# Weight slots that hold one expert's whole matrix in place of half a matrix of both experts of a pair

## The chip, the cores and the metric

The kernel runs on one NeuronCore of a Trainium2 chip. The metric is device microseconds (us) from the start to the end of one execution. Its engines are named as the profile names them: PE (matrix multiply), PEld (weight load of PE), DVE (vector), ACT (scalar), POOL and SP (here it only issues DMAs). All DMAs are moved by the core's 16 DMA engines.

## What is computed

The program is one layer of a streaming encoder for 512 prompt rows and 32 sample rows of width 1024. Attention, a short convolution and an output projection come first; then a hierarchical mixture of experts, which is the part that the change touches. Each row picks one of 8 groups and in it two of 8 experts, so two of 64. Each expert has a gate and an up matrix (1024 x 512) and a down matrix (512 x 1024), all in float32:

```
def expert_block(args):
    xb, e = args
    return (jax.nn.silu(xb @ w_gate[e]) * (xb @ w_up[e])) @ w_down[e]
```

The 64 experts have 64 x 3 x 2 MB = 384 MB (403 million bytes) of weights, and every one of them is read in each execution.

## The kernel before

The engines run separate instruction streams, written out by hand and joined by semaphores; each engine takes its instructions strictly in the written order. Nothing is moved by a scheduler.

**Pairs and blocks.** Experts are taken in 32 pairs (`NPAIR`). One pass over a pair's weights is a block: up to 64 rows of the first expert and up to 64 of the second, side by side in 128 columns of `xT`. Where an expert has more than 64 rows, the pair has another block with the same weights; the routing stage computes on the chip how many blocks there are and which pair each belongs to, and puts this into the table `oinfo`. In the matmuls of a block the two experts (`e` = 0, 1) alternate, each on its own half of the 128 output partitions.

**Slots.** `ws` has 6 slots of 128 partitions x 4096 float32 = 2 MB. A pair's weights fill all six. Before the change slots 0 and 2 hold the first and second half (in the contraction) of both experts' gate, 1 and 3 those of up, and 4 and 5 those of down (`pair_src`, lines 286 to 289). In memory a partition's share of one expert's matrix is 16 KB in one piece; a slot takes 8 KB of it from each of the two experts.

**PE, one block (`block_of_pair`, lines 857 to 883).** It waits for slot 0 and does 8 matmuls with it, then the same for slots 1, 2 and 3 (line 869); each slot is given back (`slot_used`) after its own 8. Then it transposes the next block's rows (line 846), then the hidden rows (line 853), then waits for slot 4 and does 8 matmuls, and for slot 5 and 8 more (line 880). The trace has two records for each of these float32 matmuls, so 16 a slot.

**SP (lines 433 to 438).** For each next pair and each slot in order 0 to 5 it waits until the last block of the pair now in the slot has given the slot back, and issues the load:

```
with sp.Fori(0, NPAIR - 1) as i:
    done = sp.value_load(oinfo[0:1, bass.ds(O_END + i, 1)], min_val=1, max_val=NBLK)
    for s in range(6):
        sp.wait_ge(slot_used[s], done)
        sp.dma_start(ws2[s], pair_src[s](i + 1)).then_inc(slot_ld[s], 16)
```

The first pair's six loads are issued ahead of the mixture stage, at lines 423 (slot 0), 428 (slots 2 and 5) and 431 (slots 1, 3 and 4), as soon as what lay in those slots has been used.

**ACT and DVE.** ACT makes silu of the gate product (line 1077) when slot 2 is given back, and copies half of the next block's transposed rows and half of the output; DVE multiplies with the up product (line 1394), copies the transposed hidden rows (line 1397) and the other half of the output (line 1400). POOL gathers a block's rows two blocks ahead and scatters its output rows, with small DMAs on a queue of its own.

Of the kernel before, what the change touches and what calls it, by code (L numbers as in the profile page):

```python
# [16 lines left out]
P = 128  # L17
D = 1024
KT8 = D // P
# [29 lines left out]
CAP = 64  # L49
# [34 lines left out]
def encoder_step(nc, ins, outs):  # L84
    g = ins
    y_p, y_s, nk_p, nv_p, ncv_p, nk_s, nv_s, ncv_s = outs
    with ExitStack() as ctx:
# [32 lines left out]
        ws = sb("ws", [P, 6, 4096])  # L120
# [88 lines left out]
        def route(n):  # L209
# [52 lines left out]
        xT = region(o + 2 * D, D).rearrange("p (k n) -> p k n", k=KT8)  # L262
# [3 lines left out]
        hTm = region(o + 8 * D, DE).rearrange("p (k n) -> p k n", k=4)  # L266
# [8 lines left out]
        ps = ctx.enter_context(nc.psum_tensor("ps", [P, 8, 512], F32))  # L275
# [2 lines left out]
        w_in = g["w_in"][0].rearrange("(k p) c -> p k c", p=P)  # L278
        w_ada = g["w_ada"][0].rearrange("(k p) c -> p k c", p=P)
        w_out = g["w_out"][0].rearrange("(k p) c -> p k c", p=P)  # L280
        wg2 = g["w_gate"][0].rearrange("(q e) (p k) n -> q p e (k n)", e=2, p=P)
        wu2 = g["w_up"][0].rearrange("(q e) (p k) n -> q p e (k n)", e=2, p=P)
        wd2 = g["w_down"][0].rearrange("(q e) (p k) n -> q p e (k n)", e=2, p=P)
        x_rows = [g["x_prompt"][0, P * t:P * t + P, :] for t in range(4)] + [g["x_sample"][0]]
        y_rows = [y_p[0, P * t:P * t + P, :] for t in range(4)] + [y_s[0]]
        pair_src = [lambda q: wg2[q, :, :, 0:2048], lambda q: wu2[q, :, :, 0:2048],
                    lambda q: wg2[q, :, :, 2048:4096], lambda q: wu2[q, :, :, 2048:4096],
                    lambda q: wd2[q, :, :, 0:2048], lambda q: wd2[q, :, :, 2048:4096]]
        ws2 = [ws[:, i, :].rearrange("p (e n) -> p e n", e=2) for i in range(6)]
        wi = [ws[:, 4 + i // 4, (i % 4) * 1024:(i % 4) * 1024 + 1024].rearrange("p (k n) -> p k n", k=KT8)  # L290
              for i in range(6)]

# [30 lines left out]
        slot_ld = [sem(f"slot_ld{i}") for i in range(6)]  # L323
# [34 lines left out]
        slot_used = [sem(f"slot_used{i}") for i in range(6)]  # L358
# [34 lines left out]
        @block.sync  # L393
        def _(sp):
            for t in range(NTT):
                sp.dma_start(xt[t][0:TILES[t][1], :], x_rows[t]).then_inc(x_ld[t], 16)

            sp.wait_ge(rows_ld, 16 * 9)
            sp.wait_ge(onehot_ld, 32)
            sp.wait_ge(pastk_ld, 16)  # L400
            for c in range(4):
                sp.dma_start(wstage[c], w_ada[:, :, 512 * c:512 * c + 512]).then_inc(ada_ld[c], 16)
            sp.dma_start(wk, w_in[:, :, C_K:C_K + 256]).then_inc(wk_ld, 16)
            sp.dma_start(wv, w_in[:, :, C_V:C_V + 256]).then_inc(wv_ld, 16)
            for i in range(6):
                sp.dma_start(wi[i], w_in[:, :, WI_COL[i]:WI_COL[i] + P]).then_inc(wi_ld[i], 16)
            sp.wait_ge(ada_mm, 4)
            sp.dma_start(wo_at[0].rearrange("p (k n) -> p k n", n=D), w_out[:, 0:3, :]).then_inc(wo_ld, 16)
            sp.wait_ge(v_mm, NTT)
            sp.dma_start(wstage[0], w_ada[:, :, 4 * 512:5 * 512]).then_inc(ada_ld[0], 16)  # L410
            with sp.Fori(0, NJ - 1) as j:
                for i in range(6):

                    sp.wait_ge(proj_mm, 2 + 6 * j + i + 1)
                    sp.dma_start(wi[i], w_in[:, :, bass.ds(WI_COL[i] + P + P * j, P)]).then_inc(wi_ld[i], 16)
                    if i == 1:
                        sp.wait_ge(ada_mm, j + 5)
                        sp.dma_start(wstage[0], w_ada[:, :, bass.ds(5 * 512 + 512 * j, 512)]).then_inc(ada_ld[0], 16)
            sp.wait_ge(proj_mm, 2 + 6 * (NJ - 1) + 4)
            sp.dma_start(wo_at[1].rearrange("p (k n) -> p k n", n=D), w_out[:, 3:7, :]).then_inc(wo_ld, 16)  # L420
            sp.dma_start(wo_at[2], w_out[:, 7, :]).then_inc(wo_ld, 16)
            sp.wait_ge(ada_mm, 12)
            sp.dma_start(ws2[0], pair_src[0](0)).then_inc(slot_ld[0], 16)
            sp.wait_ge(proj_mm, 2 + 6 * NJ)
            sp.wait_ge(g1_ld, 32)
            sp.wait_ge(mods_ld, 16 * 7)
            for s in (2, 5):
                sp.dma_start(ws2[s], pair_src[s](0)).then_inc(slot_ld[s], 16)
            sp.wait_ge(mix_mm, NTT)
            for s in (1, 3, 4):  # L430
                sp.dma_start(ws2[s], pair_src[s](0)).then_inc(slot_ld[s], 16)
            sp.wait_ge(oinfo_rdy, 1)
            with sp.Fori(0, NPAIR - 1) as i:
                done = sp.value_load(oinfo[0:1, bass.ds(O_END + i, 1)], min_val=1, max_val=NBLK)
                for s in range(6):

                    sp.wait_ge(slot_used[s], done)
                    sp.dma_start(ws2[s], pair_src[s](i + 1)).then_inc(slot_ld[s], 16)

            stored = sp.value_load(oinfo[0:1, O_ST:O_ST + 1], min_val=16, max_val=16 * NBLK)  # L440
            sp.wait_ge(y_st, stored)
            for t, (_, rows, _) in enumerate(TILES):
                sp.dma_start(ws[0:rows, t, 0:2 * D],
                             yc_dram[2 * P * t:2 * P * t + 2 * rows, :].rearrange("(p c) n -> p (c n)", c=2)).then_inc(yc_ld[t], 16)
            for t, (_, rows, _) in enumerate(TILES):
                sp.wait_ge(fin_rdy, t + 1)
                sp.dma_start(y_rows[t], ws[0:rows, t, 0:D]).then_inc(out_st, 16)

            sp.wait_ge(out_st, 16 * (6 + NTT))
            sp.wait_ge(kout_st, 32)  # L450
# [158 lines left out]
        def _(pe):  # L609
# [8 lines left out]
            for a in range(2):  # L618
                last = nc.tensor.transpose(ps[:, 6, P + P * a:2 * P + P * a], pastk[:, P * a:P * a + P], ident[:, :])
# [34 lines left out]
            for c in range(4):  # L654
                last = nc.tensor.transpose(ps[:, 6, P * c:P * c + P], modrow[:, c, :], ident[:, :])
# [201 lines left out]
            def block_of_pair(i, blk, u):  # L857

                loaded = pe.value_load(oinfo[0:1, bass.ds(blk + O_LD, 1)], min_val=16, max_val=16 * NPAIR)
                pe.wait_ge(mxT_act, blk + 1)  # L860
                pe.wait_ge(mxT_dve, blk + 1)
                for c in range(2):
                    for m in range(2):
                        s = 2 * c + m
                        pe.wait_ge(slot_ld[s], loaded)
                        w = ws2[s].rearrange("p e (k n) -> p e k n", k=4)
                        for k in range(4):
                            for e in range(2):
                                last = nc.tensor.matmul(ps[CAP * e:CAP * e + CAP, m, :], xT[:, 4 * c + k, CAP * e:CAP * e + CAP],  # L869
                                                        w[:, e, k, :], start=(c == 0 and k == 0), stop=(c == 1 and k == 3))  # L870
                        last.then_inc(slot_used[s], 1)
                rows_transposed(i + u, 1 - u)
                hidden_transposed(blk)
                for c in range(2):
                    pe.wait_ge(slot_ld[4 + c], loaded)
                    w = ws2[4 + c].rearrange("p e (k n) -> p e k n", k=2)
                    for k in range(2):
                        for h in range(2):
                            for e in range(2):
                                last = nc.tensor.matmul(ps[CAP * e:CAP * e + CAP, 4 + h, :], hTm[:, 2 * c + k, CAP * e:CAP * e + CAP],  # L880
                                                        w[:, e, k, 512 * h:512 * h + 512],
                                                        start=(c == 0 and k == 0), stop=(c == 1 and k == 1))
                    last.then_inc(slot_used[4 + c], 1)

            rows_transposed(0, 0)
            pe.wait_ge(oinfo_rdy, 1)
# [14 lines left out]
        def _(act):  # L901
# [171 lines left out]
                nc.scalar.activation(xT[:, 0:4, :], ps[:, 2, :].rearrange("p (k n) -> p k n", k=4), ACT.Copy).then_inc(mxT_act, 1)  # L1073

            def hidden(blk, u):
                act.wait_ge(slot_used[2], blk + 1)
                nc.scalar.activation(sg, ps[:, 0, :], ACT.Silu).then_inc(silu_rdy, 1)  # L1077
                act.wait_ge(slot_used[3], blk + 1)
                rows_out(blk + 1)
                act.wait_ge(slot_used[5], blk + 1)  # L1080
                act.wait_ge(y_dve, blk + 1)
                nc.scalar.activation(yb[:, u, 0:512], ps[:, 4, :], ACT.Copy).then_inc(y_act, 1)  # L1082
# [381 lines left out]
```

## Time and profile before

| | us |
|---|---|
| three runs | 1807.19, 1811.21, 1812.64 |
| median | 1811.21 |
| span of the profiled execution | 1811.6 |
| of it before the first block's matmuls | 767.8 |
| blocks of the mixture stage (first to last matmul) | 767.8 to 1779.3 |
| last scatter, combination and stores | 1779.3 to 1811.6 |

The times are each a whole execution; no other time of the profiled execution is given, and its span stands for it. PE is busy for 81% of the span, DVE 22%, POOL 18%, ACT 15%; the 16 DMA engines moved 491 MB, at a mean of 271 GB/s over the span. The page cuts the span into 40 slices and gives the DMA rate of each; the chain of waits follows the work that ended last backwards through whatever released it.

### The profile page before, as it was taken

To read this page: it belongs to the slowest core of one execution; us is meant where nothing else is said; L and a number is where in the kernel's file an instruction comes from. 1 tells how busy PE (TensorE), PEld (TensorE's weight loads), DVE (VectorE), ACT (ScalarE), POOL (GpSimd) and SP (SyncE) were. 2 spreads that over 40 slices of the span, in tenths; PEclk is the share of its full clock that TensorE was granted. 3 is DMA by queue.
4 is the path that set the end of the run, shared out by engine and by line. 5 is a ranking of instruction groups with operands and counts; after the bars stand their busy time and mean duration, and the time that the engine had idled before them with its cause. 6 is when DMAs were issued, how large, how long until landed. Compare 5 with 4: busy or idle time off the path is not lost.

```text
span 1811.6 us, 21590 instructions
## 1 busy us (share of the span) xinstructions
PE 1470.8 (81%) x8206; PEld 836.3 (46%) x8207; DVE 398.0 (22%) x884; ACT 269.1 (15%) x544; POOL 333.5 (18%) x522
## 2 busy tenths in 40 slices
PE   3679999999999999299977878787777777799972
PEld 2678888788889745233322222222222222233320
DVE  1633433442442232611010101010101010011104
ACT  2312312323231212001000000000000000001001
POOL 2453434344241000101101010101010010101110
PEclk8787898799789998599999999999999999999996
DMA  9451331232130544097999999999999999866995
GB/s 324 129 150 49 99 104 52 87 110 92 54 109 24 194 145 165 8 379 324 420 420 420 421 421 420 421 421 420 420 420 420 420 417 411 355 270 281 420 421 210
DMA packets 135826, 491.27 MB, mean 271 GB/s; under 512 B 14188, under 2 KB 66188, under 8 KB 86108
## 3 DMA queue, kind: packets, MB, share of 16 engines
q1 hardware_dynamic: 119648, 468.21, 64.6%
q0 software_dynamic: 12624, 13.57, 2.4%
q10 hardware_dynamic: 3532, 9.21, 1.6%
q8 instruction: 14, 0.23, 0.1%
q14 instruction: 8, 0.07, 0.0%
HBM read 495.86 MB, written 25.50 MB: 288 GB/s over the span
## 4 chain that ended last, share of the span: by engine, by line
PE 43%; DMA 43%; DVE 7%; ACT 3%; issue 3%; SPq 1%; ACTq 0%; POOL 0%; DVEq 0%; POOLq 0%
DMA ws<-in_w_down 39%; PE ps L664 13%; PE ps L880 8%; PE ps L869 6%; PE ps L789 4%; PE ps L726 3%; PE ps L757 3%; ACT arena L1000 2%; DVE arena L1183 2%; DMA ws<-in_w_in 1%; PE ps L744 1%; DMA ws<-in_w_up 1%; PE ps L809 1%; PE ps L627 1%; DVE small L1206 1%
## 5 line engine op out<-in xcount | busy, mean ns | idle before, releaser
L869 PE MATMUL ps<-ws,arena 128*64 128x512 f32 x2240 | 519.4, 612 | 139.1 <-DMA ws<-in_w_gate 79.5
L869 PEld LDWEIGHTS ps<-ws,arena 128*64 128x64 f32 x2240 | 160.9, 140 | 495.5 <-issue 322.6
L664 PE MATMUL ps<-ws_r 128*128 128x274 f32 x1600 | 300.4, 308 | 9.7 <-issue 9.7
L880 PE MATMUL ps<-ws,arena 128*64 128x512 f32 x1120 | 253.8, 598 | 45.4 <-DVE arena L1397 30.3
L664 PEld LDWEIGHTS ps<-ws_r 128*128 128x128 f32 x1600 | 250.7, 205 | 16.4 <-issue 15.1
L376 POOL TENSOR_TENSOR held<-small 128x1 f32<-128x1 f32 x195 | 38.6, 201 | 1086.6 <-ACT arena L1082 631.4
L664 PE MATMUL ps<-arena_r,ws_r 128*128 128x274 f32 x800 | 176.9, 305 | 0.0
L880 PEld LDWEIGHTS ps<-ws,arena 128*64 128x64 f32 x1120 | 75.2, 136 | 199.8 <-issue 124.6
L1394 DVE TENSOR_TENSOR arena<-arena,ps 128x512 f32<-128x512 f32 x35 | 24.1, 688 | 632.8 <-PE ps L869 632.8
L664 PEld LDWEIGHTS ps<-arena_r,ws_r 128*128 128x128 f32 x800 | 137.0, 204 | 0.0
L507 POOL TENSOR_TENSOR ws_r<-ws,ws_r 128x1024 fp32r<-128x1024 f32 x48 | 117.5, 2449 | 3.8
L1077 ACT ACTIVATE arena<-ps 128x512 f32<-128x512 f32 x35 | 20.9, 597 | 430.3 <-PE ps L869 430.3
L1400 DVE COPY arena<-ps 128x512 f32<-128x512 f32 x35 | 24.2, 692 | 274.9 <-PE ps L880 274.9
L789 PE MATMUL ps<-ws,merged 128*128 128x512 f32 (+1 forms) x160 | 73.3, 621 | 0.0
L1082 ACT ACTIVATE arena<-ps 128x512 f32<-128x512 f32 x35 | 20.9, 598 | 326.6 <-DVE arena L1400 326.6
L757 PE MATMUL ps<-vcur,arena 128*128 128x64 f32 (+2 forms) x288 | 60.1, 344 | 11.2 <-ACT arena L1016 11.0
L757 PEld LDWEIGHTS ps<-vcur,arena 128*128 128x128 f32 (+2 forms) x288 | 52.1, 250 | 20.5 <-ACT arena L1016 13.6
L726 PE MATMUL ps<-kcur,arena 64*128 64x256 f32 (+2 forms) x160 | 51.4, 456 | 9.8 <-DVE arena L1185 9.2
L1000 ACT ACTIVATE arena<-arena,small 128x256 f32<-128x256 f32 (+2 forms) x80 | 36.5, 458 | 116.1 <-DVE small L1207 116.1
L846 PEld LDWEIGHTS ps<-ident,arena 128*128 128x128 f32 x288 | 35.5, 195 | 35.2 <-issue 28.4
L1073 ACT ACTIVATE arena<-ps 128x512 f32<-128x512 f32 x36 | 21.5, 598 | 202.3 <-PE ps L846 202.3
L505 POOL CAST ws_r<-ws 128x1024 fp32r<-128x1024 f32 x48 | 51.1, 1065 | 0.0
(254 smaller groups left out, 1123.8 us busy)
## 6 DMA issues: line engine op xcount, KB each, us to landing
ws<-in_w_gate SPq DMA_DIRECT2D x64, 2048.0 KB, 26.7
ws<-in_w_down SPq DMA_DIRECT2D x64, 2048.0 KB, 26.5
ws<-in_w_up SPq DMA_DIRECT2D x64, 2048.0 KB, 26.9
ws<-in_w_ada SPq DMA_DIRECT2D x12, 2048.0 KB, 8.8
ws<-in_w_in SPq DMA_DIRECT2D x48, 512.0 KB, 3.8
ws<-yc_dram SPq DMA_DIRECT2D x4, 1024.0 KB, 8.1
merged<-in_x_prompt SPq DMA_DIRECT2D x4, 512.0 KB, 5.7
biasq_dram<-bias_dram POOLq DMA_DIRECT2D x1, 2048.0 KB, 16.3
```

Source lines behind the costliest of these rows:

```text
L376: return eng.tensor_tensor(cell, epsc, epsc, ALU.add)
L505: pool.tensor_copy(wi_hi[i], wi[i]).then_inc(w_high, 1)
L507: pool.tensor_tensor(wi_lo[i], wi[i], wi_hi[i].bitcast(F32), ALU.subtract).then_inc(w_low, 1)
L664: last = nc.tensor.matmul(ps[:, 2 * buf + h, 0:HALF], w[:, k, :], x[:, k, HALF * h:HALF * h + HALF], start=(k == 0 and part == 0), stop=(k ...
L726: nc.tensor.matmul(ps[:, S_BANK[i % 2], 0:n], qT[HD * hh:HD * hh + HD, c0:c0 + P], kcur[HD * hh:HD * hh + HD, k0:k0 + n], start=True, stop ...
L757: last = nc.tensor.matmul(ps[0:rows, 6 + hh, HD * t:HD * t + HD], pT[0:m, i % 2, P * kk:P * kk + rows], vcur[0:m, tile, :], start=(kk == f ...
L789: last = nc.tensor.matmul(ps[0:rows, 2 * (t % 2) + h, 0:512], merged[:, k, c0:c0 + rows], wo[k][:, 512 * h:512 * h + 512], start=(k == 0), ...
L846: last = nc.tensor.transpose(ps[:, 2 + k // 4, P * (k % 4):P * (k % 4) + P], src[:, k, :], ident[:, :])
L869: last = nc.tensor.matmul(ps[CAP * e:CAP * e + CAP, m, :], xT[:, 4 * c + k, CAP * e:CAP * e + CAP], w[:, e, k, :], start=(c == 0 and k == ...
L880: last = nc.tensor.matmul(ps[CAP * e:CAP * e + CAP, 4 + h, :], hTm[:, 2 * c + k, CAP * e:CAP * e + CAP], w[:, e, k, 512 * h:512 * h + 512] ...
L1000: nc.scalar.activation(s_all[0:rows, i, w0:w0 + n], s_all[0:rows, i, w0:w0 + n], ACT.Exp, bias=negm[0:rows, i:i + 1], accum_out=den[0:rows ...
L1183: ch(V.reciprocal(rq, rq))
```

## The change

Each slot now holds one whole matrix of one expert: slots 0 and 1 the gate of the first and second expert of the pair, 2 and 3 their up, 4 and 5 their down. A slot's load is 128 rows of 16 KB in place of 256 of 8 KB; its size stays 2 MB. PE waits for both slots of a matrix kind and does all 16 matmuls of it; both slots are given back at the end of the 16. Gate comes whole before up. ACT's silu waits for slots 0 and 1 in place of slot 2. The prefetch of the first pair is at the same places for the same slots.

```diff
-        pair_src = [lambda q: wg2[q, :, :, 0:2048], lambda q: wu2[q, :, :, 0:2048],
-                    lambda q: wg2[q, :, :, 2048:4096], lambda q: wu2[q, :, :, 2048:4096],
-                    lambda q: wd2[q, :, :, 0:2048], lambda q: wd2[q, :, :, 2048:4096]]
+        def matrix(s, q):
+            return (wge, wue, wde)[s // 2][q, s % 2]
...
-                    sp.dma_start(ws2[s], pair_src[s](i + 1)).then_inc(slot_ld[s], 16)
+                    sp.dma_start(ws[:, s, :], matrix(s, i + 1)).then_inc(slot_ld[s], 16)
...
-                for c in range(2):
-                    for m in range(2):
-                        s = 2 * c + m
-                        pe.wait_ge(slot_ld[s], loaded)
-                        w = ws2[s].rearrange("p e (k n) -> p e k n", k=4)
-                        for k in range(4):
-                            for e in range(2):
-                                last = nc.tensor.matmul(ps[CAP * e:CAP * e + CAP, m, :], xT[:, 4 * c + k, CAP * e:CAP * e + CAP],
-                                                        w[:, e, k, :], start=(c == 0 and k == 0), stop=(c == 1 and k == 3))
-                        last.then_inc(slot_used[s], 1)
+                for m in range(2):
+                    for e in range(2):
+                        pe.wait_ge(slot_ld[2 * m + e], loaded)
+                    w = ws[:, 2 * m:2 * m + 2, :].rearrange("p e (k n) -> p e k n", k=KT8)
+                    for k in range(KT8):
+                        for e in range(2):
+                            last = nc.tensor.matmul(ps[CAP * e:CAP * e + CAP, m, :], xT[:, k, CAP * e:CAP * e + CAP],
+                                                    w[:, e, k, :], start=(k == 0), stop=(k == KT8 - 1))
+                            if k == KT8 - 1:
+                                last.then_inc(slot_used[2 * m + e], 1)
...
-                for c in range(2):
-                    pe.wait_ge(slot_ld[4 + c], loaded)
-                    w = ws2[4 + c].rearrange("p e (k n) -> p e k n", k=2)
...
-                    last.then_inc(slot_used[4 + c], 1)
+                for e in range(2):
+                    pe.wait_ge(slot_ld[4 + e], loaded)
+                w = ws[:, 4:6, :].rearrange("p e (k n) -> p e k n", k=4)
...
+                            if k == 3 and h == 1:
+                                last.then_inc(slot_used[4 + e], 1)
...
             def hidden(blk, u):
-                act.wait_ge(slot_used[2], blk + 1)
+                act.wait_ge(slot_used[0], blk + 1)
+                act.wait_ge(slot_used[1], blk + 1)
```

How the instructions stand, on PE for one block: `ws` is the slots, `arena` holds `xT` and the hidden rows, `ps` the sums; `slot_ld` counts landed loads. Before:

```order
L869 MATMUL ps<-ws,arena 64x512 [waits slot_ld0,mxT_dve,mxT_act]
L869 MATMUL ps<-ws,arena 64x512 x7
L869 MATMUL ps<-ws,arena 64x512 [waits slot_ld1]
...
L869 MATMUL ps<-ws,arena 64x512 [waits slot_ld2]
...
L869 MATMUL ps<-ws,arena 64x512 [waits slot_ld3]
...
L846 MATMUL ps<-ident,arena 128x128 [waits xg_ld1]
...
L853 MATMUL ps<-ident,arena 128x128 [waits hm_rdy]
L853 MATMUL ps<-ident,arena 128x128 x3
L880 MATMUL ps<-ws,arena 64x512 [waits slot_ld4,hTm_rdy]
L880 MATMUL ps<-ws,arena 64x512 x7
L880 MATMUL ps<-ws,arena 64x512 [waits slot_ld5]
```

The same block in the changed kernel (its lines are three less for the same code):

```order
L865 MATMUL ps<-ws,arena 64x512 [waits slot_ld0,slot_ld1,mxT_dve,mxT_act]
L865 MATMUL ps<-ws,arena 64x512 x15
L865 MATMUL ps<-ws,arena 64x512 [waits slot_ld3,slot_ld2]
L865 MATMUL ps<-ws,arena 64x512 x15
L840 ISA
L843 MATMUL ps<-ident,arena 128x128 [waits xg_ld1]
L843 MATMUL ps<-ident,arena 128x128 x7
L850 MATMUL ps<-ident,arena 128x128 [waits hm_rdy]
L850 MATMUL ps<-ident,arena 128x128 x3
L877 MATMUL ps<-ws,arena 64x512 [waits slot_ld5,slot_ld4,hTm_rdy]
L877 MATMUL ps<-ws,arena 64x512 x15
```

Six groups of 8 matmuls, each behind one slot, have become three groups of 16, each behind two slots; the count of matmuls is the same.

On SP, in the loop that loads the next pair, before (`slot_used` counts how often a slot was given back):

```order
L438 ISA [waits slot_used0]
L438 DMA ws<-in_w_gate 128x2x2048
L438 DMA ws<-in_w_up 128x2x2048 [waits slot_used1]
L438 ISA [waits slot_used2]
L438 DMA ws<-in_w_gate 128x2x2048
L438 DMA ws<-in_w_up 128x2x2048 [waits slot_used3]
L438 DMA ws<-in_w_down 128x2x2048 [waits slot_used4]
```

and in the changed kernel:

```order
L435 ISA [waits slot_used0]
L435 DMA ws<-in_w_gate 128x4096
L435 ISA [waits slot_used1]
L435 DMA ws<-in_w_gate 128x4096
L435 DMA ws<-in_w_up 128x4096 [waits slot_used2]
L435 DMA ws<-in_w_up 128x4096 [waits slot_used3]
L435 DMA ws<-in_w_down 128x4096 [waits slot_used4]
```

The order of the slots and the waits is the same; which matrix a slot takes, and the shape of the transfer, are not.

## Rows read from the trace of the kernel before

**Rows 1.** Page, the chain that ended last: by engine, by line
```profile
PE 43%; DMA 43%; DVE 7%; ACT 3%; issue 3%; SPq 1%; ACTq 0%; POOL 0%; DVEq 0%; POOLq 0%
DMA ws<-in_w_down 39%; PE ps L664 13%; PE ps L880 8%; PE ps L869 6%; PE ps L789 4%; PE ps L726 3%; PE ps L757 3%; ACT arena L1000 2%; DVE arena L1183 2%; DMA ws<-in_w_in 1%; PE ps L744 1%; DMA ws<-in_w_up 1%; PE ps L809 1%; PE ps L627 1%; D
```

**Rows 2.** Page: DMA rate of 40 slices; one group of instructions
```profile
GB/s 324 129 150 49 99 104 52 87 110 92 54 109 24 194 145 165 8 379 324 420 420 420 421 421 420 421 421 420 420 420 420 420 417 411 355 270 281 420 421 210
...
L1394 DVE TENSOR_TENSOR arena<-arena,ps 128x512 f32<-128x512 f32 x35 | 24.1, 688 | 632.8 <-PE ps L869 632.8
```

**Rows 3.** Timeline of PE, one pair: start, us, operation, xcount, [idle before]
```profile
979.14 3.65 PE L869 MATMUL ps<-ws,arena 128*64 128x512 f32 x16 [1.41 <-DMA ws<-in_w_gate]
984.02 3.65 PE L869 MATMUL ps<-ws,arena 128*64 128x512 f32 x16 [1.23 <-DMA ws<-in_w_up]
989.48 3.65 PE L869 MATMUL ps<-ws,arena 128*64 128x512 f32 x16 [1.81 <-DMA ws<-in_w_gate]
994.62 3.65 PE L869 MATMUL ps<-ws,arena 128*64 128x512 f32 x16 [1.49 <-DMA ws<-in_w_up]
...
1000.75 3.65 PE L880 MATMUL ps<-ws,arena 128*64 128x512 f32 x16 [0.86 <-DVE arena L1397]
1005.07 3.65 PE L880 MATMUL ps<-ws,arena 128*64 128x512 f32 x16 [0.67 <-DMA ws<-in_w_down]
```

**Rows 4.** The chain in order of time: start, us, what
```profile
838.17 3.65 PE ps L880 x16
841.83 13.73 PE ps L869 x64
...
1565.91 27.98 DMA ws<-in_w_down
1593.93 3.65 PE ps L880 x16
1597.58 13.73 PE ps L869 x64
1613.79 7.09 PE ps L880 x32
...
1775.60 3.68 PE ps L880 x16
```

**Rows 5.** Timeline of SP, loads around the stretches without DMA: start, us, what
```profile
773.87 0.39 SPq L438 DMA_DIRECT2D ws<-in_w_gate  x1
777.13 0.39 SPq L438 DMA_DIRECT2D ws<-in_w_up  x1
...
845.46 0.38 SPq L438 DMA_DIRECT2D ws<-in_w_gate  x1
848.73 0.37 SPq L438 DMA_DIRECT2D ws<-in_w_up  x1
...
1601.21 0.38 SPq L438 DMA_DIRECT2D ws<-in_w_gate  x1
...
1647.80 0.38 SPq L438 DMA_DIRECT2D ws<-in_w_gate  x1
1651.08 0.37 SPq L438 DMA_DIRECT2D ws<-in_w_up  x1
```

**Rows 6.** DMA 601 to 605 us, w_out, rows of 4 KB: packets, MB, share
```profile
q1 hardware_dynamic: 415, 1.68, 102.1%
```

**Rows 7.** DMA 645 to 652 us, two slots, rows of 8 KB
```profile
q1 hardware_dynamic: 382, 3.00, 101.1%
```

**Rows 8.** DMA 1060 to 1180 us, slots beside gathers and scatters
```profile
q1 hardware_dynamic: 6490, 50.05, 100.1%
q0 software_dynamic: 1053, 0.42, 1.3%
```

**Rows 9.** PE, a group after a longer wait; granted clock of that stretch
```profile
1546.66 8.79 PE L869 MATMUL ps<-ws,arena 128*64 128x512 f32 x32 [2.57 <-DMA ws<-in_w_gate]
...
1546.00:1556.00 10.00, 9.34 (x37) 3.15 (x38) 0.44 (x1) 0.60 (x1) 1.59 (x5) 0.83 1.01 413
```

More of the change, by code:

```diff
@@ L280, in encoder_step @@
         w_out = g["w_out"][0].rearrange("(k p) c -> p k c", p=P)
-        wg2 = g["w_gate"][0].rearrange("(q e) (p k) n -> q p e (k n)", e=2, p=P)
-        wu2 = g["w_up"][0].rearrange("(q e) (p k) n -> q p e (k n)", e=2, p=P)
-        wd2 = g["w_down"][0].rearrange("(q e) (p k) n -> q p e (k n)", e=2, p=P)
+        wge, wue, wde = (g[f"w_{n}"][0].rearrange("(q e) (p k) n -> q e p (k n)", e=2, p=P) for n in ("gate", "up", "down"))
         x_rows = [g["x_prompt"][0, P * t:P * t + P, :] for t in range(4)] + [g["x_sample"][0]]
         y_rows = [y_p[0, P * t:P * t + P, :] for t in range(4)] + [y_s[0]]
-        pair_src = [lambda q: wg2[q, :, :, 0:2048], lambda q: wu2[q, :, :, 0:2048],
-                    lambda q: wg2[q, :, :, 2048:4096], lambda q: wu2[q, :, :, 2048:4096],
-                    lambda q: wd2[q, :, :, 0:2048], lambda q: wd2[q, :, :, 2048:4096]]
-        ws2 = [ws[:, i, :].rearrange("p (e n) -> p e n", e=2) for i in range(6)]
+        def matrix(s, q):
+            return (wge, wue, wde)[s // 2][q, s % 2]
         wi = [ws[:, 4 + i // 4, (i % 4) * 1024:(i % 4) * 1024 + 1024].rearrange("p (k n) -> p k n", k=KT8)
@@ L422, in _ @@
             sp.wait_ge(ada_mm, 12)
-            sp.dma_start(ws2[0], pair_src[0](0)).then_inc(slot_ld[0], 16)
+            sp.dma_start(ws[:, 0, :], matrix(0, 0)).then_inc(slot_ld[0], 16)
             sp.wait_ge(proj_mm, 2 + 6 * NJ)
@@ L427, in _ @@
             for s in (2, 5):
-                sp.dma_start(ws2[s], pair_src[s](0)).then_inc(slot_ld[s], 16)
+                sp.dma_start(ws[:, s, :], matrix(s, 0)).then_inc(slot_ld[s], 16)
             sp.wait_ge(mix_mm, NTT)
             for s in (1, 3, 4):
-                sp.dma_start(ws2[s], pair_src[s](0)).then_inc(slot_ld[s], 16)
+                sp.dma_start(ws[:, s, :], matrix(s, 0)).then_inc(slot_ld[s], 16)
             sp.wait_ge(oinfo_rdy, 1)
@@ L872, in block_of_pair @@
                 rows_transposed(i + u, 1 - u)
                 hidden_transposed(blk)
-                for c in range(2):
-                    pe.wait_ge(slot_ld[4 + c], loaded)
-                    w = ws2[4 + c].rearrange("p e (k n) -> p e k n", k=2)
[L877 to L882, printed above, removed]
-                    last.then_inc(slot_used[4 + c], 1)
+                for e in range(2):
+                    pe.wait_ge(slot_ld[4 + e], loaded)
@@ new lines, in block_of_pair @@
+                w = ws[:, 4:6, :].rearrange("p e (k n) -> p e k n", k=4)
+                for k in range(4):
+                    for h in range(2):
+                        for e in range(2):
+                            last = nc.tensor.matmul(ps[CAP * e:CAP * e + CAP, 4 + h, :], hTm[:, k, CAP * e:CAP * e + CAP],
+                                                    w[:, e, k, 512 * h:512 * h + 512], start=(k == 0), stop=(k == 3))
+                            if k == 3 and h == 1:
+                                last.then_inc(slot_used[4 + e], 1)
```

## The prediction

> **What bounds the kernel now.** I read the chain of waits first. DMA and PE each hold 43% of it, and one item, the loads of w_down, has 39% [rows 1]. Those loads are not special: they are where PE waits for the last of a pair's six slots, so the mixture stage follows the stream of slot loads. The slices of the page agree: from the twentieth on the stream runs at 417 to 421 GB/s, and then comes a dip to 355, 270 and 281 before it recovers [rows 2]. The timeline of one pair shows the same from PE's side: each group of 16 records takes 3.65 us and then waits for the next slot; from the last down group to the next gate group PE is idle for 1.41 us [rows 3]. A pair takes some 31 us there, six slots at about 5.2.
>
> The dip is where pairs need a second block. 35 blocks ran for 32 pairs [rows 2]. A second block brings no load: SP may not refill a slot until the last block of the pair has given it back. The chain shows it twice. At 838.17 the last slot has landed, PE does 3.65 us of down, then the second block's 64 records start at 841.83 and run through without a wait [rows 4]; the next load is issued only at 845.46, 3.8 us (with its issue) after the second block began, when slot 0 came back [rows 5]. At 1593.93 it happens again [rows 4], with two pairs in a row that need two blocks: loads at 1601.21 and then not before 1647.80 [rows 5]; between, PE is the bound. So the critical path of the stage is:
>
> - PE's first block until its first slot comes back (773.87), 12 loads, landed at 838.17;
> - down of the last slot, first slot of the second block (845.46), 144 loads, landed at 1593.9;
> - down of the last slot, two and a fraction blocks of PE, first slot back (1647.80), 24 loads, landed at 1775.6;
> - down of the last slot, 3.68 us, and the tail.
>
> On this path are 180 loads, and seven small stretches of PE work between loads, whose length is how finely slots are given back and waited for.
>
> **The change, part by part.** *Giving slots back later.* A gate slot now comes back after 32 records in place of 16. In the same free-running blocks the old slot 1 came back after 32 records, so its load's issue is the new one: 777.13 against 773.87 (+3.26), 848.73 against 845.46 (+3.27), 1651.08 against 1647.80 (+3.28) [rows 5]. At each of the three the DMA engines have nothing queued, so all three count: **+9.8**.
>
> *Waiting for both halves of down.* When the last slot lands, 16 records were left (3.65 us); now all 32 are. A run of 32 takes 7.09 [rows 4]. That is +3.44 at 838, at 1594 and at the end: **+10.3**.
>
> *The second block at 1597.* The pair behind it is loaded from 7.1 us after that block's start in place of 3.8. Six loads of 5.2 after that end at 38.3, and to this comes the start and landing of a load, for which I have no row of its own: an estimated 0.5 to 2. PE wants the down matrices a block (23.3, from 1597.58 to 1613.79 + 7.09) and 16.2 later, at 39.5 [rows 4]. So between in time and 0.8 late: **+0.4**. Before, PE could begin with half of down, so there was room.
>
> *The steady stretches.* Slots 0 and 1 come back about 7.1 us after slot 1 lands; four loads, 20.7 us, are still ahead in the queue then. The same holds for the other two couples. That leaves over 11 us before the DMA engines run dry, so the later return costs **0** there. What hides it is this queue; if its cover went, each us would be paid in each of some 28 pairs. PE's own waits get longer (from 1.2 to 1.8, to about 3.3: two slots, 10.3, less a group of 7.1) but sum to the same idle time. After the last landing of a pair PE works 7.1 and the next gate group can start at 10.3, so PE does not become the bound.
>
> *The packets.* A slot is 8 rows of 16 KB on each DMA engine in place of 16 of 8 KB. The trace has no 16 KB packet, so its price is bounded by neighbours. A 4 KB packet took 1.021 x 64 engine-us / 415 = 157 ns (159 without a few tiny ones) [rows 6]. An 8 KB packet took 1.011 x 112 / 366 (the 382 less 16 tiny) = 309 ns [rows 7]. Two small ones less one large: 2 x 159 - 309 = 9 ns that a packet costs whatever its size. With it a 16 KB packet takes 609, and a slot saves 8 x 9 = 0.075 us. Over 180 loads: **-13.5**. The ends: nothing, if long packets are cut up or run no faster (0), and as much again or more, if what crowding adds is by packet too: in the stage itself the 8 KB packet took 1.001 x 1920 / 6110 (50.05 MB by 8192 bytes) = 314.5 ns [rows 8], 5.5 more than alone. By packet, that saves 8 x 5.5 = 0.044 more a slot, 180 x 0.044 = 8 us. I take 13.5, since it is what rows of this transfer's own kind give.
>
> The Trainium skill (DMA: Bandwidth & Descriptors, "Why small descriptors are slow") puts a packet's overhead at about 3 bus cycles and 32 bytes of metadata, some 4 cycles of the 850 MHz fabric or 4.7 ns by its figures; by that estimate the saving would be about 7 us and the sum about +14. Rows 6 and 7 show twice that, and the measurement decides.
>
> *The clock.* PE was granted the full 2.4 GHz in nearly all of this stage; once in a while it fell to 1.2 GHz, as after a wait of 2.57 us: a group of 32 took 8.79 us in place of 7.09, at a mean granted clock of 0.83 [rows 9]. Now waits of 3.3 us come twice a pair. In the steady stretches a lost 1.7 us hides in the next wait. On the path it would count at most five times; I take **+1**.
>
> *Nothing for:* the prefetch (same slots, same moments, and the first block waits for none of them), silu (released 32 records before the up product ends in place of 16), matmul and weight-load counts (equal), gathers and scatters (two blocks ahead; longer packets beside them delay them by a microsecond or two of over 20).
>
> **Sum:** 9.8 + 10.3 + 0.4 - 13.5 + 1 = **+8.0**. The profiled span of 1811.6 stands 0.4 above the median of the runs, 1811.2; from the median it is **1819.2 us**. A measurement can tell about 0.3%, 5.4 us, so this is slower by little more than can be told: two terms of 20 and 13 us against each other.
>
> **The rivals.**
> *Long packets bring nothing* (the transfer is cut back into 8 KB pieces, so in this respect the change does not do what it says, or the engines run no faster): 1811.2 + 21.5 = 1833. For it: the stream already moves 421 GB/s and packets overlap to over 100% busy. Against it: the fixed share is visible from 4 to 8 KB. Chance 0.15.
> *Faster.* Each end of a packet is a point where an engine may turn to the gather queue, and half of these points vanish. A load in the stage costs (1593.9 - 845.46) / 144 = 5.20 us against 16 x 0.309 = 4.94 alone. If half of that 0.26 goes with the points and 0.075 with the fixed cost, 0.2 x 180 = 37 us are saved: 1811.2 + 21.5 - 37 = 1796. It decides from 21.5 / 180 = 0.12 us a load on. Against it: part of the 0.26 is the gathers' own packets, whose number stays (1.3% of busy time [rows 8], 0.07 a load on the mean engine). Chance 0.17.
> *The clock falls at each longer wait.* Then five path groups take up to 1.75 us longer and the up group ends late ahead of each down: 1811.2 + 7 + 9 = 1827. The Trainium skill (TensorE: Matmul & The Clock Gate, "HAM oscillation — how this bites in real kernels") describes just that: matmul bursts shorter than the wait for the next slice start cold each time. Here the bursts are twice as long as the waits, and rows 9 is the exception. Chance 0.12.
> *The queue's cover fails* and each pair stalls: with over 11 us of room, 0.03; at 1 us a pair it would be about 1847.
>
> **The numbers.** The forecast has 0.53. Its own span, from the bounds of the packet cost, is 1811 to 1826. The range for 8 in 10 reaches over most of both neighbours: 1803 to 1833. Slower by over 0.3% (from 1816.6): most of the forecast, 0.33, and nearly all of the three slow rivals, 0.25, together 0.58. Within 0.3%: 0.17 of the forecast and 0.08 of the rivals' edges, 0.25. Faster (below 1805.8): 0.17.
>
> **What would show it.** The chain should have w_down followed by 32 records of down at three places; the first load after each dry stretch should be issued 7.1 us after its block began; the packets over 8 KB should be half as many, each near 609 to 620 ns; a steady pair should take about 30.5 us against 31.0. A steady pair at 31.0 means the first rival, below 30.3 the second. If the dry stretches are not about 7 us longer at both places, or DMA runs dry between 900 and 1560, the reading of the path is wrong.

## The result, and the profile after

| | before | after |
|---|---|---|
| median of 13 runs each | 1811.21 us | 1821.15 us |
| ratio | | 1.0061 (95% interval 1.0042 to 1.0079) |
| span of the profiled execution | 1811.6 | 1823.4 |

The changed kernel is slower by about 11 us by the ratio (8 to 14 by its interval), and by 11.8 in the two profiled executions. The forecast was +8.0.

The page of the changed kernel, its DMA rate in 40 slices, its main DMA queue and its chain:

```profile
GB/s 325 125 151 47 98 109 46 98 109 104 40 98 23 206 131 164 16 381 270 427 427 427 426 427 424 417 426 415 415 424 427 411 414 409 335 285 279 427 424 166
...
q1 hardware_dynamic: 95072, 468.21, 63.4%
...
PE 47%; DMA 38%; DVE 7%; ACT 3%; issue 3%; SPq 1%; ACTq 0%; POOL 0%; DVEq 0%; POOLq 0%
DMA ws<-in_w_up 32%; PE ps L865 16%; PE ps L661 13%; PE ps L786 4%; PE ps L877 4%; DMA ws<-in_w_down 3%; PE ps L723 3%; PE ps L754 3%; ACT arena L997 2%; DVE arena L1181 2%; DMA ws<-in_w_ada 2%; PE ps L741 1%; PE ps L806 1%; PE ps L624 1%; 
```

The stream now runs at 427 GB/s in many slices, where it had 420 or 421 [rows 2], but others are at 409 to 417. Over the whole steady stretch the gain is smaller, 421 GB/s against 419, first the kernel before, then the changed one:

```profile
910.00:1560.00 650.00, 504.43 (x2268) 171.86 (x2266) 56.05 (x84) 51.75 (x74) 65.58 (x168) 0.98 1.01 419
...
910.00:1560.00 650.00, 515.08 (x2300) 205.50 (x2299) 56.04 (x84) 51.73 (x74) 66.55 (x170) 0.96 1.01 421
```

(Columns: stretch, its length, busy time of PE, PEld, DVE, ACT and POOL, granted clock, DMA share, GB/s.) What the packets are worth is therefore read below from the time of a pair and from a run with the short packets, not from the slices.

The chain has shifted: 43% DMA has become 38%, 43% PE has become 47%, and the load that PE waits for on the chain is no longer w_down but w_up [rows 1]. That is the main thing the forecast had not said: it expected w_down followed by 32 records of down at three places.

The chain of the changed kernel in order of time, around the stretches without DMA and at the end:

```profile
909.90 7.07 PE ps L865 x31
917.52 22.94 DMA ws<-in_w_up
940.60 7.07 PE ps L865 x31
...
1551.91 8.50 PE ps L865 x31
...
1583.25 9.89 PE ps L865 x32
1595.61 7.09 PE ps L877 x32
1602.70 13.73 PE ps L865 x64
...
1772.78 8.78 PE ps L865 x32
1784.04 7.14 PE ps L877 x32
```

From 1583.25 on PE works through: up, hidden rows, down. It no longer stops for the landing of down, as it did at 1593.93 in the kernel before [rows 4]. From 909.90 to 1583.25 lie 22 pairs: 30.61 us each. In the kernel before a pair took 31.0: these two groups, the last of down in their pairs, lie 21 pairs apart.

```profile
911.85 3.65 PE L880 MATMUL ps<-ws,arena 128*64 128x512 f32 x16 [0.68 <-DMA ws<-in_w_down]
...
1562.21 3.65 PE L880 MATMUL ps<-ws,arena 128*64 128x512 f32 x16 [0.65 <-DMA ws<-in_w_down]
```

The loads around the dry stretches, from the timeline of SP:

```profile
778.31 0.92 SPq L435 DMA_DIRECT2D ws<-in_w_gate  x2
...
856.01 0.89 SPq L435 DMA_DIRECT2D ws<-in_w_gate  x2
...
1609.75 0.89 SPq L435 DMA_DIRECT2D ws<-in_w_gate  x2
...
1656.51 0.89 SPq L435 DMA_DIRECT2D ws<-in_w_gate  x2
```

and the blocks they belong to, from the timeline of PE:

```profile
769.02 15.99 PE L865 MATMUL ps<-ws,arena 128*64 128x512 f32 x64 [0.83 <-ACT arena L1070]
...
841.90 7.09 PE L877 MATMUL ps<-ws,arena 128*64 128x512 f32 x32 [1.58 <-DMA ws<-in_w_down]
848.79 13.93 PE L865 MATMUL ps<-ws,arena 128*64 128x512 f32 x64
...
1572.23 7.09 PE L865 MATMUL ps<-ws,arena 128*64 128x512 f32 x32 [2.26 <-DMA ws<-in_w_gate]
1583.25 9.89 PE L865 MATMUL ps<-ws,arena 128*64 128x512 f32 x32 [3.93 <-DMA ws<-in_w_up]
1593.07 1.16 PE L843 MATMUL ps<-ident,arena 128*128 128x128 f32 x8
1594.07 0.70 PE L850 MATMUL ps<-ident,arena 128*128 128x128 f32 x4
1595.61 7.09 PE L877 MATMUL ps<-ws,arena 128*64 128x512 f32 x32 [0.85 <-DVE arena L1395]
...
1649.29 13.93 PE L865 MATMUL ps<-ws,arena 128*64 128x512 f32 x64
```

At 841.90 down waited for its load, 1.58 us. At 1595.61, and at 1784.04 too, it waited 0.85 and 0.87 us for the hidden rows (L1395): by the trace its load had landed before.

With these the whole difference can be laid out along the path (us; before from [rows 4, 5], with 767.8 and 1779.3 as first and last matmul. The starts of the blocks are taken from the timeline of PE: 841.66, 1597.41 and 1644.00 before, 848.79, 1602.53 and 1649.29 after; the chain has them 0.17 later. The forecast's +1 for the clock belongs to no single row):

| stretch | before | after | difference | forecast |
|---|---|---|---|---|
| start to first block | 767.8 | 769.0 | +1.2 | 0 |
| first block to first load | 6.1 | 9.3 | +3.2 | +3.3 |
| 12 loads, to the start of down (before: of its last half) | 64.3 | 63.6 | -0.7 | -0.9 |
| down to the second block | 3.5 | 6.9 | +3.4 | +3.4 |
| second block to first load | 3.8 | 7.2 | +3.4 | +3.3 |
| 144 loads, to the start of down | 748.5 | 739.6 | -8.9 | -10.8 |
| down to the second block | 3.5 | 6.9 | +3.4 | +3.4 |
| two blocks of PE | 46.6 | 46.8 | +0.2 | +0.4 |
| third block to first load | 3.8 | 7.2 | +3.4 | +3.3 |
| 24 loads, to the start of down | 127.8 | 127.5 | -0.3 | -1.8 |
| down at the end | 3.7 | 7.1 | +3.4 | +3.4 |
| tail | 32.3 | 32.3 | 0.0 | 0 |

The seven small stretches of PE work came out within 0.2 each. The stretches of loads saved 9.9 in place of 13.5, and the start of the program, which the change does not touch, differs by 1.2 between these two executions.

### The profile page after: what moved, and what is told of

It reads as the page before. It is cut to its first block, busy times and chain, and to the rows that moved or that the text cites. A ratio compares the mean times of both kernels' runs of the same rounds, so it can differ in the third digit from the quotient of the medians.

```text
span 1823.4 us, 21695 instructions
## 1 busy us (share of the span) xinstructions
PE 1485.6 (81%) x8206; PEld 882.5 (48%) x8207; DVE 398.2 (22%) x884; ACT 268.9 (15%) x544; POOL 332.8 (18%) x522
## 4 chain that ended last, share of the span: by engine, by line
PE 47%; DMA 38%; DVE 7%; ACT 3%; issue 3%; SPq 1%; ACTq 0%; POOL 0%; DVEq 0%; POOLq 0%
DMA ws<-in_w_up 32%; PE ps L865 16%; PE ps L661 13%; PE ps L786 4%; PE ps L877 4%; DMA ws<-in_w_down 3%; PE ps L723 3%; PE ps L754 3%; ACT arena L997 2%; DVE arena L1181 2%; DMA ws<-in_w_ada 2%; PE ps L741 1%; PE ps L806 1%; PE ps L624 1%; DVE small L1204 1%
## 5 line engine op out<-in xcount | busy, mean ns | idle before, releaser
L865 PE MATMUL ps<-ws,arena 128*64 128x512 f32 x2240 | 534.0, 633 | 137.3 <-DMA ws<-in_w_up 72.8
L865 PEld LDWEIGHTS ps<-ws,arena 128*64 128x64 f32 x2240 | 192.7, 145 | 476.8 <-issue 475.6
L877 PE MATMUL ps<-ws,arena 128*64 128x512 f32 x1120 | 251.4, 601 | 45.1 <-DMA ws<-in_w_down 32.2
L877 PEld LDWEIGHTS ps<-ws,arena 128*64 128x64 f32 x1120 | 87.0, 138 | 185.4 <-issue 138.6
L1070 ACT ACTIVATE arena<-ps 128x512 f32<-128x512 f32 x36 | 21.5, 597 | 362.9 <-PE ps L843 362.9
L1080 ACT ACTIVATE arena<-ps 128x512 f32<-128x512 f32 x35 | 20.9, 597 | 324.5 <-DVE arena L1398 324.5
L754 PE MATMUL ps<-vcur,arena 128*128 128x64 f32 (+2 forms) x288 | 58.7, 337 | 11.3 <-ACT arena L1013 11.0
L723 PE MATMUL ps<-kcur,arena 64*128 64x256 f32 (+2 forms) x160 | 55.2, 494 | 9.9 <-DVE arena L1183 9.4
L786 PEld LDWEIGHTS ps<-ws,merged 128*128 128x128 f32 (+1 forms) x160 | 28.6, 181 | 41.9 <-issue 41.7
## 6 DMA issues: line engine op xcount, KB each, us to landing
ws<-in_w_up SPq DMA_DIRECT2D x64, 2048.0 KB, 18.1
```

The lines of the kernel that those rows point to most:

```text
L723: nc.tensor.matmul(ps[:, S_BANK[i % 2], 0:n], qT[HD * hh:HD * hh + HD, c0:c0 + P], kcur[HD * hh:HD * hh + HD, k0:k0 + n], start=True, stop ...
L754: last = nc.tensor.matmul(ps[0:rows, 6 + hh, HD * t:HD * t + HD], pT[0:m, i % 2, P * kk:P * kk + rows], vcur[0:m, tile, :], start=(kk == f ...
L786: last = nc.tensor.matmul(ps[0:rows, 2 * (t % 2) + h, 0:512], merged[:, k, c0:c0 + rows], wo[k][:, 512 * h:512 * h + 512], start=(k == 0), ...
```

## The experiments

The theory after the result: late giving back (+10), down waited for as a whole (+10), packets (-12 to -13), nothing in the steady stretches, and 3 to 4 where the clock falls. The rivals: that packets are indifferent, or that one of the two costs alone makes the difference. All ratios are to the kernel before, with their 95% intervals.

**coarse_8k.** The waits of the changed kernel with the packets of the kernel before.

```diff
-        pair_src = [lambda q: wg2[q, :, :, 0:2048], lambda q: wu2[q, :, :, 0:2048],
-                    lambda q: wg2[q, :, :, 2048:4096], lambda q: wu2[q, :, :, 2048:4096],
+        pair_src = [lambda q: wg2[q, :, :, 0:2048], lambda q: wg2[q, :, :, 2048:4096],
+                    lambda q: wu2[q, :, :, 0:2048], lambda q: wu2[q, :, :, 2048:4096],
...
+                for m in range(2):
+                    for c in range(2):
+                        pe.wait_ge(slot_ld[2 * m + c], loaded)
+                    for k in range(KT8):
+                        w = ws2[2 * m + k // 4].rearrange("p e (k n) -> p e k n", k=4)
...
+                            if k == KT8 - 1:
+                                last.then_inc(slot_used[2 * m + e], 1)
```

Down likewise: both slots waited for, both given back at the end.

> The waits and the giving back of the changed kernel, with the 8 KB packets of the kernel before: slots are halves of both experts, but PE waits for both slots of a kind and gives both back after 32 records. Theory (path terms +20.5, packets -12, clock +3 to 4, steady stretches 0): all costs and no packet saving, so 1811 + 20.5 + 4 = 1835, about 14 over the changed kernel; a steady pair at 31.0 us; dry stretches and the three runs of down as in the changed kernel. Rival (packet length is indifferent, the finer waits alone make the measured +10): equal to the changed kernel, 1821. Rival (late giving back starves the steady stream): steady pair well over 31.0 us and more than 1840.

Measured: 1834.68 us, ratio 1.0136 (1.0117 to 1.0155). Its chain in the steady stretch:

```profile
910.89 8.62 PE ps L868 x31
...
1562.57 8.76 PE ps L868 x32
```

That is 21 pairs in 651.7 us, 31.03 each, as in the kernel before; the changed kernel's 21 from 909.90 to 1551.91 took 30.57. The waits alone cost 1.36%, about 25 us; with 16 KB packets 0.61% is left. So the packets are worth about 14 us here, give or take 5 by the two intervals, and they act in the steady stream: 0.46 us a pair between these two executions, 0.08 a load. Both rivals fall: the packets are not indifferent, and the steady stream is not starved by the late giving back.

**down_both_8k.** Only down is taken as a whole; all else as before.

```diff
                 for c in range(2):
                     pe.wait_ge(slot_ld[4 + c], loaded)
+                for c in range(2):
                     w = ws2[4 + c].rearrange("p e (k n) -> p e k n", k=2)
...
-                    last.then_inc(slot_used[4 + c], 1)
+                                if c == 1 and k == 1 and h == 1:
+                                    last.then_inc(slot_used[4 + e], 1)
```

> The kernel before, except that down waits for slots 4 and 5 together and gives both back at the end. Theory: three runs of 32 records in place of 16 on the path, 3 x 3.44 = +10.3, so 1821 to 1822; first loads after the dry stretches still issued 3.8 us after the block began. Rival (the wait hides behind the loads in flight, only the giving back of gate counts): 1811.

Measured: 1828.81 us, ratio 1.0099 (1.0075 to 1.0122), 18 us over the kernel before, where 10 was expected. The timeline of PE at the landing near 838:

```profile
837.22 9.48 PE L881 MATMUL ps<-ws,arena 128*64 128x512 f32 x32 [5.40 <-DMA ws<-in_w_down]
```

The run of 32 took 9.48, not 7.09; at the two later places on the path the chain has 8.55 and 8.80. So 2.4 + 1.5 + 1.7 = 5.6 of the missing 8 are PE at the lower clock: the wait ahead was 5.4 us, and over the steady stretch the granted clock was 0.90 where the kernel before had 0.98. The other 2 are within the interval and have no cause shown.

```profile
910.00:1560.00 650.00, 523.30 (x2264) 195.01 (x2265) 55.99 (x84) 51.73 (x74) 64.57 (x167) 0.90 1.01 415
```

The columns are those given above. The term of 3.44 a place stands; a wait of this length makes it dearer.

**down_halves_16k.** The changed kernel with down put back as it was.

```diff
+        def matrix(s, q):
+            if s >= 4:
+                return wd2[q, :, :, 2048 * (s - 4):2048 * (s - 4) + 2048]
+            return (wge, wue)[s // 2][q, s % 2]
```

with the matmuls of down as in the kernel before.

> The changed kernel with down alone put back to halves of both experts (8 KB packets, two waits); gate and up stay whole. Theory: -10.3 for the three runs of down, + 60 path loads x 0.07 = 4 for the lost packet saving: 1821 - 6 = 1815, and a load of down at 5.2 us against 5.1. Rival (the packets save nothing): 1811. Rival (gate's late return makes all of the measured cost): 1821.

Measured: 1823.95 us, ratio 1.0065 (1.0041 to 1.0088): nothing gained over the changed kernel, where 6 us less was expected. The total is that of the rival that puts the whole cost on the late return of gate, but coarse_8k and down_both_8k speak against that rival, and there is another reason. The end of the timeline of PE shows it:

```profile
1772.76 7.09 PE L873 MATMUL ps<-ws,arena 128*64 128x512 f32 x32 [2.52 <-DMA ws<-in_w_up]
1779.78 1.16 PE L851 MATMUL ps<-ident,arena 128*128 128x128 f32 x8
1780.77 0.68 PE L858 MATMUL ps<-ident,arena 128*128 128x128 f32 x4
1782.32 7.09 PE L885 MATMUL ps<-ws,arena 128*64 128x512 f32 x32 [0.87 <-DVE arena L1403]
```

Down may start with its first half, but up, taken whole, began only when its second slot landed. From there 7.1 of up and 2.5 of hidden rows go by, so down starts 9.6 us after that landing. Its last slot (two loads, 10.3) lands while the first 16 records run, and 32 records run in one piece. Waited for as a whole, down would start at 10.3: so while up is whole the finer wait is worth about 0.7 us a place, an estimate from these numbers, and not 3.44. The expectation had counted one branch of two that end at nearly the same moment.

**up_whole.** The same point from the other side: gate and down in halves, only up whole. The order of the slots is that of the changed kernel, so both halves of gate come before up.

```diff
+            if s in (2, 3):
+                return wue[q, s % 2]
+            return (wg2, wd2)[s // 4][q, :, :, 2048 * (s % 2):2048 * (s % 2) + 2048]
```

> Only up is held as whole matrices (slots 2 and 3, 16 KB packets, one wait); gate and down are halves of both experts, given back after 16 records each. Theory: up is given back and waited for off the path, so no path term is left; a third of the packet saving stays, 60 x 0.07 = 4: 1807, with the first load after a dry stretch 3.8 us after the block began and 16 records of down after the last landing. Rival (the longer up group ends too late for down, above all where the clock falls): +1.5 to 3.4 at three places, 1812 to 1817.

Measured: 1820.03 us, ratio 1.0046 (1.0029 to 1.0063). The theory as written was wrong by over 10 us; what came is the mechanism of the rival, above the rival's range of 1812 to 1817. Its timeline of PE at 1582 and its loads:

```profile
1582.24 9.80 PE L881 MATMUL ps<-ws,arena 128*64 128x512 f32 x32 [6.61 <-DMA ws<-in_w_up]
...
1594.52 7.09 PE L893 MATMUL ps<-ws,arena 128*64 128x512 f32 x32 [0.85 <-DVE arena L1411]
1601.43 7.04 PE L873 MATMUL ps<-ws,arena 128*64 128x512 f32 x32
```

From the landing of up to the next block 19.2 us go by: 9.8 of up at a fallen clock, 2.5, 7.1. In the kernel before it is two loads and 3.65, about 14.0. At the other two places it is 18.9 and 18.1, so together about 14 more, less 4 of packets: 10. The ratio gives 8, with an interval from 5 to 11. Even at full clock the sum 7.1 + 2.5 + 7.1 is 2.7 over the 14.0. The first loads after the dry stretches were issued early again (3.8 us after the block began), so none of this comes from giving back.

**gate_both_8k.** Only gate is taken as a whole, with 8 KB packets. For this the two halves of gate are loaded and used ahead of those of up, where the kernel before alternates them.

```diff
+                for c in range(2):
+                    pe.wait_ge(slot_ld[c], loaded)
+                for k in range(KT8):
+                    w = ws2[k // 4].rearrange("p e (k n) -> p e k n", k=4)
...
+                for c in range(2):
+                    pe.wait_ge(slot_ld[2 + c], loaded)
...
+                    last.then_inc(slot_used[2 + c], 1)
```

> 8 KB packets; slots in the order gate, gate, up, up, down, down (halves of both experts); only gate is waited for and given back as a whole, up and down after 16 records each. Theory: first load after each dry stretch 7.1 in place of 3.8 us after its block began, 3 x 3.3 = +9.9, and 16 records of down after each last landing: 1821; where the clock falls in the longer wait before gate the lost time is made up before down or adds up to 1.8 at three places, 1821 to 1826. Rival (giving back late hides in the start of the block): 1811.

Measured: 1823.88 us, ratio 1.0061 (1.0039 to 1.0082), 11 us over, in the expected range. The load after the dry stretch, on SP, came 7.2 us after its block began at 843.24:

```profile
850.46 0.98 SPq L438 DMA_DIRECT2D ws<-in_w_gate  x2
```

At the two other places the first load is 3.4 us later against its block than in the kernel before, as here: about 10 of the 11. But the expected 16 records of down after each last landing did not come. Down ran its 32 in one piece at all three places, as at the second:

```profile
1575.78 9.45 PE L867 MATMUL ps<-ws,arena 128*64 128x512 f32 x32 [5.31 <-DMA ws<-in_w_gate]
...
1594.57 7.09 PE L887 MATMUL ps<-ws,arena 128*64 128x512 f32 x32 [0.87 <-DVE arena L1405]
```

From the landing of gate to the next block 25.7 us go by, where four loads and 3.65 are 24.4; at full clock PE would need 23.4. So the late giving back costs what the forecast had for it, without longer packets, and the slowed group adds a little that the total does not separate.

**gate_mid_whole.** An attempt at the packets without either cost: the slots go up half, gate 0, gate 1, up half, down halves.

```diff
-        pair_src = [lambda q: wg2[q, :, :, 0:2048], lambda q: wu2[q, :, :, 0:2048],
+        pair_src = [lambda q: wu2[q, :, :, 0:2048], lambda q: wge[q, 0], lambda q: wge[q, 1],
```

> Order up half, gate of expert 0, gate of expert 1, up half, down halves: only gate whole (16 KB packets) and neither first nor last among gate and up. Theory: first slot given back after 16 records and 16 records of down after the last landing as in the kernel before, a third of the packet saving (-4); the whole gate group begins two slots after the half before it, and its 7.1 leave PE 1.0 late at three places: 1810 with the clock at full speed, 1815 to 1818 where it falls in the 6.7 us wait before gate. Rival (the packets alone decide): 1807.

Measured: 1821.31 us, ratio 1.0057 (1.0033 to 1.0081), some 3 over the range for a falling clock and 14 over the rival by which the packets alone decide. The timeline of PE near 1580:

```profile
1580.75 9.98 PE L878 MATMUL ps<-ws,arena 128*64 128x512 f32 x32 [6.42 <-DMA ws<-in_w_gate]
1590.55 3.62 PE L869 MATMUL ps<-ws,arena 128*64 128x512 f32 x16
...
1596.63 7.09 PE L890 MATMUL ps<-ws,arena 128*64 128x512 f32 x32 [0.87 <-DVE arena L1408]
```

Gate waits 6.4 us for two slots, the clock falls, the group takes 9.98, and down runs its 32 records in one piece again, as in the variants before. From the landing of gate to the next block, at 1603.55, it is 22.8 us, where three loads and 3.65 are about 19.2; at the other two places it is 21.4 and 22.8. That is 9 to 10 more, of which a third of the packets gives back 4. The ratio has 10, with an interval from 6 to 15, so some 4 us stay without an account. None of the variants built here beats the kernel before.

**after_fill and down_both_fill.** The identity is multiplied with itself, into a bank that nobody reads, to see whether the long waits are what lets the clock fall: 16 matmuls between gate and up of the changed kernel, or 24 before the wait for down of down_both_8k.

```diff
+                for _ in range(24):
+                    nc.tensor.matmul(ps[:, 7, 0:P], ident[:, :], ident[:, :], start=True, stop=True)
```

> The changed kernel with 16 small matmuls of the identity (into a bank nobody reads) between gate and up of each block, so that PE is not idle there as long. Theory (longer waits let the clock fall; a slowed up group makes PE, not the last landing, the start of down at the path's three places): up groups behind a wait take 7.07 us in place of 8.5 to 9.9, far fewer stretches at half clock between 785 and 1790 us, down at the end starts about 1.5 earlier against the landing of up; that saves 3 to 4 on the path, and the filler itself costs its own length, 2 to 3.5, in each of the two free-running blocks at 1600: total 1820 to 1825, about the changed kernel. Rival (the fall has to do with something else than the wait): up groups still at 8.5 and more, 1826 and over.

> down_both_8k with 24 small matmuls of the identity before down waits for its two slots. Theory: in down_both_8k the clock fell in the 5 us wait and each down took 8.5 to 10 in place of 7.09, which is what its time had over the expected 1822. With the filler the down groups behind a landing take 7.1, -2.2 at three places; the filler's own length (3 to 5) is paid in the two free-running blocks at 1600: total 1826 to 1832, and the second block after the landing near 838 starts 7.1 after it. Rival (down's long groups come from reading two slots that have just landed, not from the clock): still 8.5 to 10.

Measured: after_fill 1835.66 us, ratio 1.0118 (1.0083 to 1.0153); down_both_fill 1852.09 us, ratio 1.0217 (1.0190 to 1.0244). Both totals are far over what was expected. That of after_fill lies where its rival had it (1826 and over), but without the rival's sign, slow up groups. Their timelines of PE:

```profile
1585.26 3.84 PE L861 MATMUL ps<-ident 128*128 128x128 f32 x32
1589.03 7.09 PE L867 MATMUL ps<-ws,arena 128*64 128x512 f32 x32
```

```profile
1608.63 5.62 PE L875 MATMUL ps<-ident 128*128 128x128 f32 x48 [0.87 <-DVE arena L1401]
1614.18 7.09 PE L883 MATMUL ps<-ws,arena 128*64 128x512 f32 x32
```

and the steady stretches of both, in the columns given above:

```profile
910.00:1560.00 650.00, 581.36 (x2996) 270.45 (x2994) 56.00 (x84) 52.34 (x75) 67.35 (x174) 0.98 1.00 422
```

```profile
910.00:1560.00 650.00, 605.13 (x3314) 289.17 (x3312) 56.66 (x85) 51.98 (x75) 65.52 (x170) 0.99 1.01 416
```

On the clock the theory holds: with the filler the granted clock is 0.98 and 0.99 (the changed kernel had 0.96, down_both_8k 0.90), and the group behind it takes 7.09. The gate groups of after_fill, which have no filler ahead of them, still took 8.5 to 10.0 in 10 of 15 cases behind waits of 2.2 to 3.3 us. On the total it was wrong: a filler of 3.8 or 5.6 us is paid in every block that PE bounds, and since it makes a free-running block 27.2 or 28.9 us long in place of 23.3, PE bounds more of the blocks: in both kernels PE runs without a wait through the first five blocks and more. So the price of the clock by itself, without a filler's own cost, was not measured; it is read from the durations only.

## Why the prediction was right

It named the direction, and its sum of +8.0 stands against a measured 11 us. By its steps:

- *What bounds the kernel*: right as to the three dry places and the 180 loads between. The order of events before each place came as told only at the first, where down waited for its load. At the other two PE was already the bound, from the landing of up on.
- *Giving slots back later, +9.8*: measured 3.2 + 3.4 + 3.4 = 10.0 in the profile, and 11 us in gate_both_8k, where it stands alone with what the longer wait adds.
- *Waiting for both halves of down, +10.3*: the size is right (3 x 3.4), the cause was only half told. The forecast spoke of the wait for the last slot of down. down_halves_16k shows that taking this wait away brings next to nothing while up is whole: the branch from the landing of up through the hidden rows to down is almost as long (9.6 us at full clock against 10.2 for two loads). Each of the two coarse waits makes down run as 32 records at the three places by itself, together they cost this once. The forecast did not look at the branch through up, so that its size came out owes something to luck.
- *The second block at 1597, +0.4*: 0.2.
- *The steady stretches, 0*: right. coarse_8k runs its pairs at 31.03, the kernel before at 31.0.
- *Packets, -13.5 (9 ns a packet)*: right in size. In the profile after, between 1060 and 1180 us:

```profile
DMA packets 4496, 50.57 MB, mean 421 GB/s; under 512 B 1325, under 2 KB 1325, under 8 KB 1438
## 3 DMA queue, kind: packets, MB, share of 16 engines
q1 hardware_dynamic: 3436, 50.10, 99.1%
```

50.10 MB are 3058 packets of 16 KB, each 0.991 x 1920 / 3058 = 622 ns, against 2 x 314.5 = 629 in the kernel before [rows 8]. That saves 7 ns where 9 had been worked out, which would be 10 us over 180 loads; the time of a pair gives 0.07 to 0.08 a load, 13 to 14 us, and so does the comparison of coarse_8k with the changed kernel, within 5. The Trainium skill's overhead (DMA: Bandwidth & Descriptors, "Why small descriptors are slow") gives, by an estimate from its figures, some 4.7 ns a packet and 7 us in all; the traces here show more. The forecast's own span ended at 1826, but the upper end that it names, no saving at all, is 1833; no row gives 1826.
- *The clock, +1*: the term that was mis-sized. At 1583.25 and 1772.78 the group after a wait of 3.9 and 3.8 us took 9.89 and 8.78 in place of 7.09, and since up is on the path there, PE and not the landing set the start of down: 12.4 and 11.3 us after the landing of up, where two loads take about 10.2. That is an estimated 3.3 in place of 1. With it the stretches of loads come to 9.9 + 3.3 = 13.2, against the 13.5 of the packets.

The rest, 1.2 us, lies before the first block, in code that is the same in both kernels. Among the ten profiled executions of this document the first matmul of the first block lies between 763.7 and 769.0 us, so this is scatter, and the median of many runs should hold little of it.

The rivals. *Long packets bring nothing* and *faster* both needed another pace of the stream than the 30.6 us a pair that came. *The clock falls at each longer wait* came in part: it fell at a good many, with a mean granted clock of 0.96 over the steady stretch in place of 0.98, but the fall costs only where PE is on the path. The Trainium skill (TensorE: Matmul & The Clock Gate, "HAM oscillation — how this bites in real kernels") tells of such falls for bursts of matmuls that are shorter than their wait for DMA. The trace agrees in kind, though here the groups (7.1 us) are longer than the waits.

## What to carry to other kernels

When a stream of loads bounds a stage, look for the places where the stream stops: there each microsecond between the landing of the last buffer and the giving back of the first is paid in full, and a coarser wait costs it although the steady stream hides it. Merging two buffers into one wait doubles the work that is left after the last landing and before the first return. A coarse wait further upstream does the same as soon as its group and what follows take longer than the loads still to come; so check all branches to the end before refining one of them. Count the fixed cost of a packet from two sizes in the trace: here the step from 8 to 16 KB was worth 1 to 1.5% of the stream, less than the coarser waits cost.

## What was not expected of the hardware

- The last load ahead of a dry place lands long after the stream has thinned out. In the kernel before, the stretch ahead of the landing at 1593.9:

```profile
1580.00:1590.00 10.00, 7.54 (x42) 3.10 (x38) 1.98 (x3) 1.20 (x2) 0.00 (x0) 1.00 0.29 108
```

The 16 DMA engines were busy 29% on average, and yet the last of the queued slots landed only after it. In the changed kernel the same 10 us have 59%. This looks as if most engines had finished their share while some had a backlog, but the trace does not tell the engines apart, so that is not shown, nor is a cause.
- With the coarser return the queue of loads is shorter: a load's median time from issue to landing fell from about 27 to 18 us, and between slices at 427 GB/s there are some at 409 to 417, where the kernel before held 420 evenly until late [rows 2]. The pair's time did not suffer.
- Behind one long wait a group ran at the lower clock each time. In down_both_8k, up_whole, gate_both_8k and gate_mid_whole the timelines show 102 groups of 32 records behind waits of 3.2 to 6.7 us, and all took 8.4 to 10.1 us in place of 7.1. In the changed kernel 38 of the 39 groups behind waits under 2 us took 7.1, and 20 of the 32 behind waits of 2.1 to 4.1 took 8.4 to 9.9.
